# Two-layer decoder trunk on eight cores: two blocks of the first search bisected beside the down projection, pauses between attention segments, and value projections dealt among the rope items

## The edit

- The first search (`search_steps(0)`) ends ahead of the bisections of its last pair, blocks 6 and 7. `last_pair` deals these, their masks and transposes as side work beside the down steps, four bisections to a group, while blocks 0 to 5 are attended; blocks 6 and 7 are attended afterwards. Scores and masks of the first search get buffers of their own (`I8`, `mk8`), the transposes of blocks 6 and 7 take a bank of the main ring, and the exponentials of blocks below 8 wait for the scores only.
- `runs` is rewritten: the products of a new segment are held back for one group (`pause`), exponentials may run ahead as far as the buffers allow (`room`), and up to two parts of products go in one group. The odd attention has 7 exponential buffers in place of 5.
- Value projections are dealt between the rope items, four steps behind each row's end, in both odd projections (half of the first chunk's and all of the second's) and partly in the second even one.
- The GpSimd sum of squares (`SA`) comes right behind its square instead of ahead of the next one. Loads `BL` and `AL` wait for the row stores counted at the search's first score and no later.

```diff
@@ -20,7 +20,7 @@
...
 ITERS = 15
-NEX = 5
+NEX = 7
 NEXA = 7
@@ -58,8 +58,11 @@
...
 def sq_steps(gi, c, k2):
-    added = k2 > 1 and (gi, c) != LAST
-    return ([("SA", gi, c, k2 - 1)] if added else []) + [("SQ", gi, c, k2)]
+    if (gi, c) == LAST:
+        return [("SQ", gi, c, k2)]
+    if by_vector(gi, c):
+        return ([("SA", gi, c, k2 - 1)] if k2 > 1 else []) + [("SQ", gi, c, k2)]
+    return [("SQ", gi, c, k2)] + ([("SA", gi, c, k2)] if k2 in (1, 2) else [])
 
@@ -175,12 +178,16 @@
...
     yield from late
+    values = list(even_values(h, b))
+    if h:
+        spill = joined(spill, {row_end(6 + 2 * r): values[r:r + 1] for r in range(4)})
+        values = values[4:]
     for n, s in rope_items(0, h):
...
         yield from norm_end(0, 2)
-    yield from even_values(h, b)
+    yield from values
     if h == 0:
@@ -214,18 +221,22 @@
...
 
-def odd_proj(h, late, spill, first=()):
+def row_end(r):
+    return 4 * r + r // 2 + 3
+
+
+def odd_proj(h, late, spill):
     a, b = 2 * h, 2 * h + 1
...
     yield ("VM", 1, h)
-    yield from odd_values(h, a)
-    yield from first
+    values = list(odd_values(h, a))
+    yield from values[:16]
     yield from late
+    values = values[16:] + list(odd_values(h, b))
+    spill = joined(spill, {row_end(1 + r): values[4 * r:4 * r + 4] for r in range(len(values) // 4)})
     for n, s in rope_items(1, h):
...
         yield from spill.get(n, ())
-    yield from spill.get("end", ())
-    yield from odd_values(h, b)
 
@@ -247,6 +258,8 @@
...
                 yield ("ML", 8 * h + k)
+            if h == 0:
+                return
         for it in range(ITERS):
@@ -261,6 +274,12 @@
...
                 yield ("TP", i, g)
+
+
+def last_pair():
+    bisections = [("BI", i, it) for it in range(ITERS) for i in (6, 7)]
+    return [bisections[n:n + 4] for n in range(0, 2 * ITERS, 4)] + [[("MK", 6), ("MK", 7)], [], [("TP", 6, 0), ("TP", 7, 0)],
+                                                                   [("ML", 6), ("ML", 7)], [], [("BL", 0, 0, 0), ("BL", 0, 0, 1)]]
 
@@ -287,21 +306,41 @@
...
 
-def runs(segs, behind):
+def runs(segs, behind, pause, room):
 
...
         for n in range(0, len(x), 2):
-            parts.append((x[n:n + 2], v[n:n + 2], ends if n + 2 >= len(x) else []))
+            parts.append((x[n:n + 2], v[n:n + 2], ends if n + 2 >= len(x) else [], n == 0))
     due = []
-    for n in range(len(parts) + behind):
-        group = list(parts[n][0]) if n < len(parts) else []
-        if n >= behind:
-            group += parts[n - behind][1]
-            due += [(n + k, x) for k, x in parts[n - behind][2]]
+    n = e = v = held = out = 0
+    while v < len(parts):
+        group = []
+        begun = e
+        if e < len(parts) and out + len(parts[e][0]) <= room:
+            group += parts[e][0]
+            out += len(parts[e][0])
+            e += 1
+        taken = 0
+        while v < begun and taken < 2:
+            wait = behind if e < len(parts) else 1
+            if parts[v][3] and v and held < pause and e < len(parts) and out + 2 <= room:
+                held += 1
+                break
+            if begun - v < wait + taken:
+                break
+            held = 0
+            group += parts[v][1]
+            out -= len(parts[v][1])
+            due += [(n + k, x) for k, x in parts[v][2]]
+            v += 1
+            taken += 1
+            if v < len(parts) and parts[v][3] and pause:
+                break
         due.sort(key=lambda x: x[0])
...
             group.append(due.pop(0)[1])
+        n += 1
         yield group
@@ -340,19 +379,27 @@
...
 
-def topk_groups(h):
+def topk_groups(h, blocks):
     segs = []
-    for i in range(8 * h, 8 * h + 8):
+    for i in blocks:
         segs.append(([("AE", i, j) for j in range(i + 1)], [("AV", i, j) for j in range(i + 1)],
...
     ahead = 2 if h else 4
-    for g in runs(segs, 2):
+    for g in runs(segs, 1, 1, NEXA):
         out = []
...
             out.append(s)
-            if s[0] == "AE" and s[2] == s[1] and s[1] + ahead < 8 * h + 8:
+            if s[0] == "AE" and s[2] == s[1] and s[1] + ahead < (8 if h else 6) * (h + 1):
                 out.append(("ML", s[1] + ahead))
         yield out
+
+
+def first_topk():
+    early, late = list(topk_groups(0, range(6))), list(topk_groups(0, (6, 7)))
+    side = last_pair()
+    while len(early) < len(side):
+        early.append([])
+    return [g + (side[n] if n < len(side) else []) for n, g in enumerate(early)] + [[]] + late
 
@@ -362,7 +409,7 @@
...
             segs.append((ke, kv, [(0, ("UF", hp, c)), (1, ("UG", hp, c)), (2, ("UH", hp, c))]))
-    for g in runs(segs, 1):
+    for g in runs(segs, 1, 1, NEX):
         out = []
@@ -447,9 +494,7 @@
...
     yield ("RING", (0, 1), (4, 2))
-    yield ("BL", 0, 0, 0)
-    yield ("BL", 0, 0, 1)
-    yield from spread(down_steps(0, 0, 1, 1), topk_groups(0), 0.0, 0.97)
+    yield from spread(down_steps(0, 0, 1, 1), first_topk(), 0.0, 0.97)
     yield ("QS",)
@@ -459,7 +504,7 @@
...
     yield ("BL", 1, 0, 1)
-    yield from spread(down_steps(1, 0, 0, 5), topk_groups(1), 0.0, 0.97)
+    yield from spread(down_steps(1, 0, 0, 5), topk_groups(1, range(8, 16)), 0.0, 0.97)
     yield from spread(odd_proj(0, late_norm(5, 0), joined(quarters(("HL", 2, 0), 9, 18, 27, 36),
@@ -516,6 +561,7 @@
...
         self.rows = 0
+        self.rows_at = {}
         self.kept = {}
@@ -868,6 +914,8 @@
...
             A.take(s, b, b + 1)
+            if s[1] % 8 == 0 and s[2:] == (0, 0):
+                A.rows_at = {name: A.now(name) for name in ROWS_DONE}
             A.mark(s, "svb", *ATT_DONE)
@@ -891,7 +939,7 @@
...
         elif k == "TP":
-            b = A.next("search", (4, 6))
+            b = A.main() if s[1] in (6, 7) else A.next("search", (4, 6))
             A.take(s, b)
@@ -901,13 +949,17 @@
...
             h, hd, e = s[1:]
-            A.mark(s, *SEARCH_DONE, *ROWS_DONE, "ev", "em")
+            A.mark(s, *SEARCH_DONE, "ev", "em")
+            for name in ROWS_DONE:
+                A.at[(name,) + s] = A.rows_at[name]
             A.up(f"bl{e}", s, by=32 * (h + 2))
...
             h = s[1]
-            A.mark(s, *SEARCH_DONE, *ROWS_DONE, "ev")
+            A.mark(s, *SEARCH_DONE, "ev")
+            for name in ROWS_DONE:
+                A.at[(name,) + s] = A.rows_at[name]
             A.up("al", s, by=16 * (h + 2))
@@ -1194,6 +1246,8 @@
...
         mk = [tile("mk", [128, T], BF16, 189 + 4 * i) for i in range(2)]
+        I8 = [tile("I", [128, 1024], F32, o) for o in (159, 163, 172.625, 176.625)]
+        mk8 = [tile("mk", [128, 1024], BF16, 180.625 + 2 * i) for i in range(2)]
         rb = [tile("rb", [128, 2, 512], F32, 197 + 4 * i) for i in range(2)]
@@ -1216,7 +1270,7 @@
...
         eO = [tile("eO", [128, 2, 512], BF16, 182 + 2 * i) for i in range(NEX)]
-        tot = [tile("tot", [128, 512], F32, 192 + 2 * i) for i in range(2)]
+        tot = [tile("tot", [128, 512], F32, 196 + 2 * i) for i in range(2)]
         rdo = [tile("rdo", [128, 512], F32, 200 + 2 * i) for i in range(2)]
@@ -1261,6 +1315,12 @@
...
             return bank(6 + qb // 2)[:, 130 * (qb % 2):130 * (qb % 2) + 129]
+
+        def I_of(i):
+            return (I8 if i < 8 else I)[i % 4]
+
+        def mk_of(i):
+            return (mk8 if i < 8 else mk)[i % 2]
 
@@ -1420,7 +1480,7 @@
...
                         g = pe.op(eng.transpose(out=b[:, jj * 128:(jj + 1) * 128],
-                                                in_=mk[i % 2][:, (j0 + jj) * 128:(j0 + jj + 1) * 128], identity=ident))
+                                                in_=mk_of(i)[:, (j0 + jj) * 128:(j0 + jj + 1) * 128], identity=ident))
                     g.then_inc(sems["tp"], 1)
@@ -1619,7 +1679,7 @@
...
                         act.wait_ge("bp", V("bp", s) - 1)
-                    fn(mk[1][:, 0:cols], I[i % 4][:, 0:cols], AF.Sign, -1.0, bias=bd[:, 3:4],
+                    fn(mk_of(i)[:, 0:cols], I_of(i)[:, 0:cols], AF.Sign, -1.0, bias=bd[:, 3:4],
                        accum_out=bd[:, 4:5]).then_inc(sems["an"], 1)
@@ -1635,7 +1695,7 @@
...
                         act.wait_ge("ev", N("efree", s))
-                        for name in SEARCH_DONE:
+                        for name in SEARCH_DONE if s[1] >= (8 if k == "AE" else 2) else ("ia",):
                             act.wait_ge(name, N(name, s))
@@ -1828,7 +1888,7 @@
...
                     n = V("rb", s)
-                    Is = I[i % 4][:, a:a + w]
+                    Is = I_of(i)[:, a:a + w]
                     dve.wait_ge("rb", n)
@@ -1852,8 +1912,8 @@
...
                     dve.wait_ge("ia", N("ia", s))
-                    dve.op(eng.tensor_reduce(out=bd[:, 0:1], in_=I[i % 4][:, 0:cols], axis=AX.X, op=ALU.min)).then_inc(sems["b0"], 1)
-                    dve.op(eng.tensor_reduce(out=bd[:, 1:2], in_=I[i % 4][:, 0:cols], axis=AX.X, op=ALU.max)).then_inc(sems["b0"], 1)
```

(8 more changed lines are left out.)

## What the kernel has to compute

```python
D_MODEL = 1024; BATCH = 8; SEQ = 2048; DEPTH = 2; Q_BLOCK = 128; A_TOPK_MAX = 256; D_FF = 2816
...
        # dsa_attention, one block of 128 queries
        rel = jax.nn.relu(jnp.einsum('bqhd,bsd->bqhs', qib.astype(f32), k_idx32))
        iscore = jnp.einsum('bqhs,bqh->bqs', rel, wb.astype(f32)) * idx_scale
        iscore = jnp.where(causal[None], iscore, NEG_INF)
        _, sel = lax.top_k(iscore, top_k)
        ks = gather(k, sel); vs = gather(v, sel)
        s = jnp.einsum('bqhd,bqkd->bqhk', qb, ks).astype(f32) * scale
        pr = jax.nn.softmax(jnp.where(valid, s, NEG_INF), axis=-1)
        return jnp.einsum('bqhk,bqkd->bqhd', pr.astype(vs.dtype), vs)
...
def dilated_mixture(q, k, v):   # windows (128, 1), (512, 4), (2048, 16)
    ...
    alpha = jax.nn.softmax(jnp.stack(lses, 0), axis=0)
    return jnp.sum(alpha[..., None].astype(q.dtype) * jnp.stack(outs, 0), axis=0)
...
    h = x
    for i in range(DEPTH):
        h = h + 0.5 * swiglu(rms_norm(h, norm_ffn_a[i]), ffn_a_wg[i], ffn_a_wu[i], ffn_a_wd[i])
        hn = rms_norm(h, norm_mix[i])
        mix = even_mixer(...) if i % 2 == 0 else odd_mixer(...)
        h = h + mix
        h = h + 0.5 * swiglu(rms_norm(h, norm_ffn_b[i]), ffn_b_wg[i], ffn_b_wu[i], ffn_b_wd[i])
        gate = jax.nn.sigmoid(rms_norm(h, norm_ple[i]) @ ple_gate[i])
        h = h + gate * (p[i] @ ple_proj[i])
    return rms_norm(h, final_norm)
```

## Baseline

| what | value |
|---|---|
| time before | 3176.51 us, median of 3 (3166.95 to 3346.69) |
| the profiled execution's own time | 3163.54 us |
| its span, slowest core | 3162.0 us (the eight cores: 3128.8 to 3162.0) |
| TensorE busy | 2898.1 us (92%) |
| VectorE, ScalarE, GpSimd busy | 1721.0, 1361.5, 514.3 us |
| mean granted TensorE clock, slowest core | 0.972 |
| chain that ended last | PE 70%, DVE 15%, ACT 5%, issue 5%, DMA 3% |

### Profiler output for the unedited kernel

One profiled execution on the slowest core, in us unless ns is written; L12 is line 12 of the kernel. 1 busy time (PEld: TensorE's weight loads), 2 busy tenths in 40 slices (PEclk: granted clock), 3 DMA queues, 4 the chain that ended last, 5 costly groups with the idle time before them and its releaser, 6 DMA issues.

```text
span 3162.0 us, 42931 instructions; the slowest of 8 cores (3128.8 to 3162.0 us)
## 1 busy us (share of the span) xinstructions
PE 2898.1 (92%) x16596; PEld 1320.6 (42%) x16596; DVE 1721.0 (54%) x2709; ACT 1361.5 (43%) x1938; POOL 514.3 (16%) x744
## 2 busy tenths in 40 slices
PE   6999899888899998989899999899999998889997
PEld 2444334343334433444444444434444445534443
DVE  2115889457779977956475324552137325664116
ACT  2111356444456655657676216541111216752114
POOL 0011133110112143200100001330020001240010
PEclk9999899999999999999999999999999999999999
DMA  7447634456434334544555534534489645556432
GB/s 138 80 92 163 160 62 93 109 126 180 95 60 77 60 57 76 114 100 95 124 144 127 116 70 105 113 67 73 93 164 219 136 77 131 139 140 128 79 63 79
DMA packets 156361, 342.15 MB, mean 108 GB/s; under 512 B 38912, under 2 KB 65536, under 8 KB 156032
## 3 DMA queue, kind: packets, MB, share of 16 engines
q0 software_dynamic: 55456, 190.41, 35.0%
q1 hardware_dynamic: 100704, 149.01, 15.0%
HBM read 468.36 MB, written 60.33 MB: 167 GB/s over the span
## 4 chain that ended last, share of the span: by engine, by line
PE 70%; DVE 15%; ACT 5%; issue 5%; DMA 3%; POOL 1%; SPq 0%; DVEq 0%; ACTq 0%; POOLq 0%
PE pp L1279 70%; DVE hn L1706 4%; DVE t L1703 2%; DVE I L1706 2%; DVE mk L1711 1%; ACT eX L1547 1%; DVE tot L1973 1%; ACT eO L1547 1%; DMA vb_s<-vbs 1%; DVE act L1703 1%; DVE stg L1825 1%; ACT rb L1547 1%; ACT sq L1547 0%; ACT mk L1547 0%; DMA kd<-fm_s 0%
## 5 line engine op out<-in xcount | busy, mean ns | idle before, releaser
L1279 PE MATMUL pp<-hn,w 128*128 128x512 bf16 x7232 | 1648.7, 384 | 74.3 <-DVE hn L1706 38.2
L1279 PEld LDWEIGHTS pp<-hn,w 128*128 128x128 bf16 x7232 | 699.1, 99 | 961.8 <-issue 83.9
L1279 PE MATMUL pp<-act,w 128*128 128x512 bf16 x2816 | 644.3, 380 | 11.0 <-DVE act L1703 7.9
L1703 DVE TENSOR_TENSOR act<-sg,pp 128x512 bf16<-128x512 f32 x352 | 240.4, 685 | 654.2 <-PE pp L1279 636.9
L1547 ACT ACTIVATE sg<-pp 128x512 f32<-128x512 f32 x416 | 247.0, 596 | 739.7 <-PE pp L1279 735.6
L1279 PEld LDWEIGHTS pp<-act,w 128*128 128x128 bf16 x2816 | 266.1, 98 | 312.2 <-issue 21.1
L1547 ACT ACTIVATE eX<-pp 128x1024 bf16<-128x1024 f32 (+1 forms) x296 | 275.8, 978 | 163.9 <-PE pp L1279 163.1
L1547 ACT ACTIVATE sq<-h 128x1024 bf16<-128x1024 f32 x144 | 151.5, 1055 | 448.7 <-DVE h L1706 176.2
L1706 DVE SCALAR_TENSOR_TENSOR hn<-h,gsb,rstd 128x512 bf16<-128x512 f32 x256 | 218.6, 916 | 62.8 <-ACT rstd L1547 62.8
L1706 DVE SCALAR_TENSOR_TENSOR h<-pp,h 128x512 f32<-128x512 f32 x128 | 88.1, 689 | 216.5 <-PE pp L1279 215.5
L1706 DVE SCALAR_TENSOR_TENSOR I<-rb,WI,I 128x512 f32<-128x512 f32 (+3 forms) x280 | 190.8, 682 | 22.9 <-ACT rb L1547 15.4
(11 more groups left out here) (118 smaller groups left out, 2201.7 us busy)
## 6 DMA issues: line engine op xcount, KB each, us to landing
w<-ffn_a_wg POOLq DMA_DIRECT2D x44, 512.0 KB, 6.8
w<-ffn_a_wu POOLq DMA_DIRECT2D x44, 512.0 KB, 8.7
w<-ffn_b_wg POOLq DMA_DIRECT2D x44, 512.0 KB, 5.1
w<-ffn_b_wu POOLq DMA_DIRECT2D x44, 512.0 KB, 7.1
w<-ffn_a_wd POOLq DMA_DIRECT2D x32, 512.0 KB, 7.2
hs<-h SPq DMA_DIRECT2D x32, 512.0 KB, 5.8
h<-hs SPq DMA_DIRECT2D x32, 512.0 KB, 9.9
w<-ffn_b_wd POOLq DMA_DIRECT2D x32, 512.0 KB, 6.4
```

Source lines behind the costliest of these rows:

```text
L1279: return pe.op(eng.matmul(out, lhsT=lhsT, rhs=rhs, start=start, stop=stop))
L1703: return dve.op(eng.tensor_tensor(out=out, in0=a, in1=b, op=op))
```

## Expected

The kernel was taken as bound by TensorE, busy 2898 of 3162 us, so only its idle time could be won; -10 + 6 - 25 - 5 - 2 = -36 us gave about 3140 us, range 3112 to 3172.

## Timing with the edit

Run time went down by 1.0%.

The changed kernel takes 3139.3 us (median of 4) against 3171.7 us for the kernel before on the same occasions: ratio 0.990, 95% interval 0.9864 to 0.9935. It is 1% faster, and 3140 us was forecast. In some executions the cores of one die show a lower granted clock and the time is longer (3399.18 us here, 3346.69 us of the kernel before, one in each median of four); ratios, intervals and profiles leave these out.

A forecast was written before the change was run, and what follows sets the result against it.

The forecast's parts named there:

- The pause in the odd attentions: Odd attentions: the pause and seven buffers with exponentials running ahead win 25 of the 36 us TensorE waits for `tot`.
- The moved bisections: First search, blocks 6 and 7: 10 us won in the gate stage, 6 us charged in the down stage.
- Dealt values: Projections: value matmuls between row ends cover part of TensorE's wait for VectorE's rope products, 5 us won.
- The small terms: Order of GpSimd's sums of squares and narrower load waits: 1 to 3 us won together, 2 in the sum.
- The way to the other side: Bisections stall ScalarE and VectorE, down stage grows 25 us, pauses save little in short segments: about 3190 us.

## Looking back

### Why the time came out as forecast although most of its terms were off

**Outcome.** The kernel became 1% faster (3139.3 us against 3171.7 us, ratio 0.990). The main causes, each measured by putting a part back and reading the lengths of the stages (medians over the cores): the pause between attention segments (15.7 us in the two odd attentions), the new place of GpSimd's sums of squares (12.6 us, of which 9.1 us are clear of the scatter between kernels) and the load waits counted earlier (5.7 us). Against this stand the pause's price in the two top-k attentions (4.9 us), the values dealt into the odd projections (4.7 us) and the moved bisections (3.5 us, of which 2.4 us are the pause's price in that stage once more). That adds up to 23.3 us of the 30.3 us by which the cores' mean span fell between the two profiled executions; how the other 7 us are shared was not separated.

**The pause in the odd attentions: right in kind, too large.** The prediction counted 25 of the 36 us that TensorE waits for `tot`, the copies that free the accumulator banks. The stages won 7.1 and 10.6 us, 17.7 together, and the wait fell from 35.9 to 17.3 us. With the pause at zero (and the odd projections' values undealt, in other stages), the stages were 135.6 and 172.3 us (130.2 and 161.9 with it) and the wait 31.7 us. The prediction also credited seven buffers and exponentials that run ahead; in the second odd attention these are worth under 1 us (172.3 against 173.1 us with all of the old dealing), and in the first nothing (135.6 against 134.4 us). About half of the wait stays. In the changed kernel's second odd attention, for one, the group in between holds little for TensorE, and the two copies take 1.39 us:

```profile
2640.41 0.62 PE L1339 MATMUL pp<-qO,kO 64*128 64x128 bf16 x10
...
2641.10 1.39 DVE L2033 COPY tot<-pp 64x512 f32<-64x512 f32 x2
...
2642.74 1.05 PE L1339 MATMUL pp<-eO,v 128*128 128x128 bf16 x16 [1.71 <-DVE tot L2033]
```

**The moved bisections: a step that failed in sign.** The change takes the bisections of blocks 6 and 7 out of the gate stage with the first search and deals them beside the down stage behind it. The prediction won 10 us in the gate stage and charged 6 us in the down stage. Measured were 18.1 us less and 19.6 us more; with the search whole again in the gate stage the two together were 300.5 us, against 304.0 us split and 301.0 us split without the pause. Both terms were too small, and the charge by more. The prediction priced a bisection at 1.4 us, the mean over all widths; those that moved took 1.14 us each, but VectorE's also carry 0.52 us of bound updates per round, and 24 us of VectorE's work moved. The down stage was not free: before, TensorE was busy 100.38 of its 104.20 us with the clock at 1.00; after, 108.14 of 127.00 us with a granted clock of 0.93, while the gate stage's clock rose from 0.94 to 0.97 (slowest cores). On these cores TensorE's idle time in gate and down together was 22.8 + 3.8 us before and 11.9 + 18.9 us after: it moved, and the lowered clock with it. TensorE's wait for VectorE's masks did fall, from 10.5 to 1.4 us in the gate stage. In the down stage TensorE waited before only 0.9 us for `act`, 2.1 us for `QA` and 0.9 us for `sd`. Now these rows stand there (`QA` and `mTs` are copies out of PSUM, `eX` exponentials, `VA` a load):

```profile
PE pp L1548 <- DVE h L1766: 4.4, 3, 3.7
PE pp L1339 <- ACT QA L1607: 4.4, 2, 3.3
PE pp L1339 <- DMA VA<-va_s: 2.5, 1, 2.5
PE pp L1339 <- DVE h L1766: 2.2, 2, 1.8
PE pp L1482 <- ACT mTs L1607: 2.0, 1, 2.0
PE pp L1339 <- ACT eX L1607: 0.9, 1, 0.9
```

VectorE's sums `h` and ScalarE's copies `QA` come late behind the bisections, which stand ahead of them in the order of their engines. One `QA` that TensorE waited 3.26 us for, at 572.01 us, stands behind a bisection of 1.15 us that had itself waited 1.18 us for GpSimd's bound. The longest such wait, 3.72 us, with one of VectorE's bisections (`mk`, `bnd`) right ahead of the sum:

```profile
593.24 1.15 DVE L1771 TENSOR_SCALAR_CACHE_REDUCE mk<-I,bnd 128x896 bf16<-128x896 f32 x1
...
594.42 0.52 DVE L1771 TENSOR_SCALAR bnd<-bnd 128x1 f32<-128x1 f32 x2
...
594.86 0.68 DVE L1766 SCALAR_TENSOR_TENSOR h<-pp,h 128x512 f32<-128x512 f32 x1
...
595.60 0.61 PE L1548 MATMUL pp<-mats,qo 128*128 128x128 bf16 x4 [3.72 <-DVE h L1766]
```

The last bisection ends at 599 us. 13.0 of the 18.9 us of idle time lie before it and 16.2 us in the stage's first 84 us; its last 43 us ran at a clock of 1.00:

```profile
551.00:590.00 39.00, 29.95 (x182) 12.09 (x186) 29.81 (x67) 27.72 (x40) 9.38 (x27) 0.87 0.32 76
590.00:635.00 45.00, 37.82 (x274) 17.95 (x278) 20.14 (x40) 20.69 (x26) 9.67 (x14) 0.92 0.52 113
635.00:678.00 43.00, 40.37 (x297) 18.32 (x299) 19.77 (x31) 19.20 (x22) 7.20 (x8) 1.00 0.46 105
```

**Dealt values: the wrong sign in the odd projections.** The prediction expected 5 us less over the projections. With the value steps of the second even one undealt its stretch took 3.0 us more, which is within the scatter there (188.3 to 191.7 us with them dealt), so no gain is shown. The odd ones lost 4.7 us (with their values undealt, 220.7 for 221.6 us and 135.7 for 139.4 us). The reading missed what ended the wait. It was put down to VectorE's rope products `t`, but behind these stand the stores of staged rows on SyncE's queue. In the second odd projection of the changed kernel, on its slowest core:

```profile
2379.89 12.89 SPq L2140 DMA_DIRECT2D h<-hs  x1
2392.88 2.43 SPq L2140 DMA_DIRECT2D qk_s<-stg  x2
...
2399.71 19.38 SPq L2140 DMA_DIRECT2D h<-hs  x2
```

```profile
2423.10 2.02 DVE L1885 TENSOR_TENSOR stg<-t,t 128x512 bf16<-128x512 f32 x2 [23.83 <-DMA qk_s<-stg]
...
2427.53 2.72 PE L1339 MATMUL pp<-MO,w 128*128 128x512 bf16 x6 [15.19 <-DVE t L1763]
```

The DMA engines are busy for all of the time here, the two loads of `h` take 19.38 us to be issued, the store of staged rows `qk_s` takes 31 us to land, VectorE waits 23.83 us for the staging tile, TensorE waits 15.19 us for VectorE. The clock falls with it (busy us of PE, PEld, DVE, ACT, POOL, clock, DMA share, GB/s):

```profile
2360.00:2380.00 20.00, 19.95 (x93) 9.55 (x93) 14.72 (x16) 2.63 (x8) 2.12 (x4) 1.00 1.01 243
2380.00:2400.00 20.00, 19.89 (x92) 9.57 (x93) 16.25 (x15) 2.63 (x8) 1.99 (x4) 1.00 1.00 207
2400.00:2425.00 25.00, 12.29 (x57) 5.38 (x55) 1.90 (x2) 0.00 (x0) 1.20 (x3) 0.79 1.03 214
```

Before the change the same chain stood there, shorter:

```profile
2416.41 2.02 DVE L1825 TENSOR_TENSOR stg<-t,t 128x512 bf16<-128x512 f32 x2 [6.91 <-DMA qk_s<-stg]
...
2420.75 4.50 PE L1279 MATMUL pp<-w,hn 128*128 128x512 bf16 x14 [6.46 <-DVE t L1703]
```

At this point transfers and not VectorE's arithmetic set the pace, so spreading VectorE's load could not help there. That the dealing causes the loss is shown by undoing it: 139.4 to 147.8 us in six kernels with these values dealt, 135.3 and 135.7 us in two without. That it does so by putting more transfers in front of the stores is my reading of these rows, and no run tested it.

**The small terms: far too small.** Square order and load waits together were given 1 to 3 us and are worth 18.3 us (12.6 and 5.7; 11.5 us if only what is clear of the scatter counts). For the squares, the prediction missed that GpSimd's sum ran exactly while VectorE made the normalised input that TensorE waits for at each boundary. At each of the eight down stages' ends one product `hn` took 2.39 to 3.13 us before; it takes 0.74 us now, and TensorE's waits for `hn` fell from 61.8 to 45.3 us. With the old order put back the kernel took 3149.8 us, and at the first down stage's end the product and the sum beside it read:

```profile
L1763 DVE SCALAR_TENSOR_TENSOR hn<-h,gsb,rstd x1: 3129/3129/3129, 267.4 to 267.4; 128x512 bf16<-128x512 f32 x1
...
L2079 POOL TENSOR_TENSOR sq<-sq,sq x1: 2125/2125/2125, 267.9 to 267.9; 128x1024 bf16<-128x1024 bf16 x1
```

The changed kernel's four products at the same place (shortest, median and longest in ns):

```profile
L1766 DVE SCALAR_TENSOR_TENSOR hn<-h,gsb,rstd x4: 741/744/744, 266.0 to 267.9; 128x512 bf16<-128x512 f32 x4
```

The Trainium skill, page "SBUF — State Buffer", section "SBUF: two separate sides", says that a VectorE instruction with two SBUF inputs and a GpSimd instruction that reads SBUF exclude each other at a shared port pair, and that the one that starts first holds it for its whole instruction. The trace agrees that one is held until the other ends: the product reads `h` and `rstd` from SBUF, and before the change it ended 0.56 us behind the sum at all eight ends and on all eight cores. It differs on which one waits, and there the measurement decides: at seven of the eight ends the product started 0.15 to 0.44 us ahead of the sum and was the one held all the same, while the sum kept its 2.12 to 2.13 us. For the loads, the keys of the differential attention waited for row stores they do not depend on; TensorE's idle time until such a load landed fell from 8.1 to 1.2 us in the cores' mean, and with the old waits put back it was 5.0 us and the stretch 194.1 us (188.3 us in the changed kernel).

**The way to the other side** was named as 3190 us, by bisections that stall the down stage and a pause that saves little. The first half came true in part, since the down stage did grow by 19.6 us, but the gate stage gave nearly all of it back; the second half did not.

So the sum of -36 us met the measured -32 us by luck, because terms missed in opposite directions: bisections -4 predicted and +3.5 measured (2.4 of them counted in the pause's price too), pause -25 and -15.7 (-10.8 after its price in the top-k stages), values -5 and +4.7, squares and load waits -2 and -18.3. What these leave of the -32 us was not separated.

### What to carry to other kernels

Where a boundary between stages runs through a short chain on one engine, look at what every other engine does in those few microseconds: a 2 us sum on GpSimd moved out of it was worth about as much here (12.6 us) as the rearranged attention after its own price (10.8 us). Work moved here from a stage with a full VectorE to one in which TensorE was busy 100.38 of 104.20 us took its time along, although VectorE was busy only 46.13 us there. And when TensorE waits for VectorE, ask what VectorE waited for: here it was a store at a DMA share of 1.0, which no spreading of VectorE's work shortens. Spreading the transfers would be the next thing to try; no run here did.

### What the runs showed of the hardware

- Beside one GpSimd sum of 2.13 us, one VectorE product of 0.745 us took 2.39 to 3.13 us and ended 0.56 us behind the sum on every core, while its neighbours kept their time. The sum kept its length, also where it started second. Products of up to 2.6 us are left elsewhere in the changed kernel.
- Issuing a load on SyncE's queue took 0.76 us in one case and up to 15.92 us in the stretch with the DMA share at 1.0. Behind one that took 12.89 us a store whose tile had been written by 2380.64 us was issued at 2392.88 us. The loads (shortest, median and longest issue in ns, first and last start in us):

```profile
L2140 SPq DMA_DIRECT2D h<-hs x4: 764/8154/15920, 2379.9 to 2415.7; - x4
```

- The second odd projection, with a DMA share of 0.94 before and 0.89 after, varies much from core to core: 130.8 to 139.5 us before, 134.9 to 143.5 us after, where the gate stage behind it is 148.6 or 148.7 us on every core.
